# Building the convolution's diagonal weights on GpSimd, and taking eight heads as one group in the state passes

## The diff under test

The multiplication that builds the diagonals is issued on GpSimd instead of VectorE, with the same operands and the same two buffers. In state passes layer 1 takes all eight heads as one group: eight forget projections, the eight value projections, one chain over 8x512 columns, eight sets of transposes. In full passes the groups of four and their buffers stay.

```diff
             def build_diag(idx):
...
-                P.op("dve", lambda e: e.tensor_tensor(
+                P.op("pool", lambda e: e.tensor_tensor(
                     dg, ident.unsqueeze(1).to_broadcast([128, 31, 128]),
                     DWW[:, j, :].unsqueeze(2).to_broadcast([128, 31, 128]), ALU.mult),
                     reads=[ident, DWW[:, j, :]], writes=[dg])
...
+            GS = 8 if mode == "state" else 4
+            NG = 8 // GS
...
+            if mode == "full":
...
+                FL = P.buf([8, 512], F32)
+                Fb = FL[:, 0:4, :]
+                Lb = FL[:, 4:8, :]
+            else:
+                Fb = P.buf([8, 512], F32)
+                Lb = P.buf([8, 512], F32)
+            Cb = P.buf([GS, 520], F32)
+            khat = P.buf([GS, 512], BF16)
...
-                for hg in range(2):
-                    hs = list(range(hg * 4, hg * 4 + 4))
+                for hg in range(NG):
+                    hs = list(range(hg * GS, hg * GS + GS))
...
-                    dg = dec[:, hg * 4:hg * 4 + 4, :]
+                    dg = dec[:, hg * GS:hg * GS + GS, :]
                     if mode == "state":
-                        dg2 = dec[:, hg * 4:hg * 4 + 4, 0:4]
+                        dg2 = dec[:, hg * GS:hg * GS + GS, 0:4]
                         L2 = Lb.rearrange("p h (c l) -> p h c l", l=128)
-                        w.tt(L2, Ce2.to_broadcast([128, 4, 4, 128]),
+                        w.tt(L2, Ce2.to_broadcast([128, GS, 4, 128]),
                              Cb[:, :, 8:520].rearrange("p h (c l) -> p h c l", l=128), ALU.subtract)
```

More of the change, by code:

```diff
@@ L592, in build_program @@
             salloc_reset()
-            qt = P.buf([8, 512], BF16)
-            kt = P.buf([8, 512], BF16)
+            GS = 8 if mode == "state" else 4
+            NG = 8 // GS
             kTt = P.buf([4, D], BF16)
             itok = P.buf([4, D], BF16)
[L597 to L604, removed]
+            if mode == "full":
+                qt = P.buf([8, 512], BF16)
+                kt = P.buf([8, 512], BF16)
+                o32 = P.buf([8, 512], F32)
+                og = P.buf([8, T], BF16)
+                SG = P.buf([8, 512], BF16)
+                FL = P.buf([8, 512], F32)
[6 more added lines that the diff above has]
+            khat = P.buf([GS, 512], BF16)
             dec = P.buf([8, 8], F32)
             scb = P.buf([8, 128], BF16)
-            P.op("dve", lambda e: e.memset(Cb[:, :, 0:8], 0.0), writes=[Cb[:, :, 0:8]])
+            P.op("dve", (lambda cz: lambda e: e.memset(cz, 0.0))(Cb[:, :, 0:8]), writes=[Cb[:, :, 0:8]])
             for sbk in range(2):
@@ L644, in build_program @@
                     for i, h in enumerate(hs):
-                        P.op("dve", (lambda i: lambda e: e.tensor_tensor_scan(
-                            Cb[:, i, 8:520], ones512, Lb[:, i, :], 0.0, ALU.mult, ALU.add))(i),
+                        P.op("dve", (lambda co, li: lambda e: e.tensor_tensor_scan(
+                            co, ones512, li, 0.0, ALU.mult, ALU.add))(Cb[:, i, 8:520], Lb[:, i, :]),
                             reads=[ones512, Lb[:, i, :]], writes=[Cb[:, i, 8:520]])
@@ L655, in build_program @@
                     if mode == "full":
-                        w.tt(Lc, Cc, Cs.to_broadcast([128, 4, 8, 64]), ALU.subtract)
-                    dg = dec[:, hg * 4:hg * 4 + 4, :]
+                        w.tt(Lc, Cc, Cs.to_broadcast([128, GS, 8, 64]), ALU.subtract)
+                    dg = dec[:, hg * GS:hg * GS + GS, :]
                     if mode == "state":
-                        dg2 = dec[:, hg * 4:hg * 4 + 4, 0:4]
+                        dg2 = dec[:, hg * GS:hg * GS + GS, 0:4]
                         L2 = Lb.rearrange("p h (c l) -> p h c l", l=128)
-                        w.tt(L2, Ce2.to_broadcast([128, 4, 4, 128]),
+                        w.tt(L2, Ce2.to_broadcast([128, GS, 4, 128]),
                              Cb[:, :, 8:520].rearrange("p h (c l) -> p h c l", l=128), ALU.subtract)
@@ L691, in build_program @@
                         w.copy("act", kTt[:, :, h * 128:(h + 1) * 128], ptb4)
-                if sbk == 0:
+                if sbk == 0 and mode == "full":
                     dump("qt_%d" % m, qt, BF16); dump("kt_%d" % m, kt, BF16)
@@ L741, in build_program @@
                         w.copy("act", o32[:, b_ * 4:(b_ + 1) * 4, pr * 128:(pr + 1) * 128], pv)
-                dump("o32_%d_%d" % (sbk, m), o32)
                 if mode == "state":
```

## What the kernel has to compute

```python
# layer 0, convolution half
a = a_val * jax.nn.sigmoid(a_gate)
a = lax.conv_general_dilated(a, dw_w[:, None, :], window_strides=(1,),
        padding=[(CONV_WIDTH - 1, 0)], feature_group_count=D_CONV, ...) + dw_b
a = jax.nn.silu(layernorm(a, ln_g, ln_b))
...
# layer 1
q, f_raw, i, g = jnp.split(h @ w_in, 4, axis=-1)
f = lb + (1.0 - lb) * jax.nn.sigmoid(f_raw)
log_f = jnp.log(f); k = 1.0 - f
bc = jnp.cumsum(log_f in chunks)
def step(S, (qt, kt, vt, bt)):
    ...                                     # o from scores, vt and S
    b_last = bt[:, :, -1:, :]
    S = exp(b_last) * S + einsum('bhsk,bhsv->bhkv', kt * exp(b_last - bt), vt)
```

## Baseline

| what | before |
|---|---|
| time, median of 2 runs | 3367.97 us (3367.09 to 3368.85) |
| time of the profiled execution | 3366.57 us |
| its span, slowest core (core 7) | 3365.0 us |
| spans of the eight cores | 3341.3 to 3365.0 us |
| PE busy | 2710.6 us (81%) |
| DVE busy | 1237.4 us (37%) |
| ACT busy | 944.0 us (28%) |
| POOL busy | 560.0 us (17%) |
| diagonal build (DVE, line 531) | 32 times, 136.8 us |
| prefix scans (DVE, line 645) | 64 times, 73.0 us |
| chain of waits that ended last, by engine | PE 69%, DVE 12%, ACT 9%, DMA 5%, issue 4% |

### Profiler output for the unedited kernel

How to read it: one execution, slowest core, us unless ns; L and a number is a source line. 1 busy time by engine, 2 the same in 40 slices (tenths; PEclk the granted TensorE clock), 3 DMA queues, 4 the chain that set the end, 5 groups by cost and what they waited for, 6 DMA issues and landing times.

```text
span 3365.0 us, 40238 instructions; the slowest of 8 cores (3341.3 to 3365.0 us)
## 1 busy us (share of the span) xinstructions
PE 2710.6 (81%) x14304; PEld 1312.1 (39%) x14304; DVE 1237.4 (37%) x1575; ACT 944.0 (28%) x1444; POOL 560.0 (17%) x625
## 2 busy tenths in 40 slices
PE   6779995587999549699975669986879996567997
PEld 3334444333344434234443334434324433432443
DVE  2642124454221544531145552112642114554112
ACT  3231113413210433321044432104232114443111
POOL 1012122001221210122121202110012113111210
PEclk9889997698999768899986869996989998778998
DMA  6057788214678661368695926783156779563764
GB/s 98 1 51 74 66 92 75 59 14 47 61 74 88 59 87 14 29 61 83 59 90 47 89 26 65 68 77 111 10 51 63 68 77 91 51 60 38 76 60 85
DMA packets 720432, 209.95 MB, mean 62 GB/s; under 512 B 713328, under 2 KB 713584, under 8 KB 720240
## 3 DMA queue, kind: packets, MB, share of 16 engines
q0 software_dynamic: 712320, 179.87, 57.0%
q1 hardware_dynamic: 7920, 27.50, 2.4%
HBM read 378.77 MB, written 8.39 MB: 115 GB/s over the span
## 4 chain that ended last, share of the span: by engine, by line
PE 69%; DVE 12%; ACT 9%; DMA 5%; issue 4%; DVEq 0%; ACTq 0%; SPq 0%; POOLq 0%
PE PS L253 67%; ACT SB L270 6%; DVE SB L273 5%; DVE SB L284 3%; DMA SB<-ffn_w 3%; PE PS L257 2%; DVE SB L645 2%; DMA SB<-xp 2%; ACT SB L288 2%; ACT L270 1%; DVE SB L531 1%; DVE SB L280 1%; DVE SB L290 1%; DMA SB<-hg_w_in 0%; DMA y<-SB 0%
## 5 line engine op out<-in xcount | busy, mean ns | idle before, releaser
L253 PE MATMUL PS<-SB 128*128 128x512 bf16 (+3 forms) x13632 | 2592.7, 350 | 325.1 <-ACT SB L270 108.3
L253 PEld LDWEIGHTS PS<-SB 128*128 128x128 bf16 (+1 forms) x13632 | 1215.0, 101 | 1686.2 <-issue 568.3
L270 ACT ACTIVATE SB<-SB 128x512 bf16<-128x512 f32 (+7 forms) x469 | 328.6, 749 | 788.2 <-DVE SB L273 424.7
L273 DVE TENSOR_TENSOR SB<-PS,SB 128x512 bf16<-128x512 f32 (+1 forms) x376 | 247.6, 668 | 806.5 <-PE PS L253 787.0
L270 ACT ACTIVATE SB<-PS 128x512 f32<-128x512 f32 (+2 forms) x476 | 270.3, 582 | 927.6 <-PE PS L253 907.5
L293 POOL DMA_DIRECT2D SB<-ffn_w x312 | 295.2, 947 | 1351.1 <-PE PS L253 1325.4
L273 DVE TENSOR_TENSOR SB<-SB,PS 128x512 f32<-128x512 f32 x288 | 194.0, 686 | 541.9 <-PE PS L253 537.4
L257 PE MATMUL PS<-SB 128*128 128x128 f32 (+1 forms) x672 | 129.5, 353 | 324.0 <-DVE SB L273 213.7
L273 DVE TENSOR_TENSOR SB<-SB 128x512 f32<-128x512 f32 (+12 forms) x325 | 279.9, 885 | 150.9 <-ACT SB L270 112.6
L284 DVE SCALAR_TENSOR_TENSOR SB<-SB 128x512 bf16<-128x512 f32 (+3 forms) x336 | 219.2, 721 | 231.2 <-ACT SB L270 229.1
L293 POOL DMA_DIRECT2D SB<-hg_w_in x192 | 170.3, 892 | 510.7 <-PE PS L253 379.6
(11 more groups left out here) (19 smaller groups left out, 106.6 us busy)
## 6 DMA issues: line engine op xcount, KB each, us to landing
SB<-ffn_w POOLq DMA_DIRECT2D x264, 256.0 KB, 5.0
SB<-hg_w_in POOLq DMA_DIRECT2D x192, 256.0 KB, 7.7
SB<-ffn_w POOLq DMA_DIRECT2D x48, 704.0 KB, 8.7
SB<-xp SPq DMA_DIRECT2D x36, 512.0 KB, 4.1
SB<-cp_w_in POOLq DMA_DIRECT2D x48, 256.0 KB, 7.1
SB<-cp_w_out POOLq DMA_DIRECT2D x32, 256.0 KB, 8.6
y<-SB SPq DMA_DIRECT2D x16, 512.0 KB, 2.6
SB<-hg_w_out POOLq DMA_DIRECT2D x16, 256.0 KB, 5.5
```

Of the source, the lines that this page charges most:

```text
L253: self.P.op("pe", lambda e: e.matmul(out, lhsT, rhs, start=start, stop=stop, skip_group_check=skip), reads=[lhsT, rhs], writes=[out])
L270: self.P.op("act", lambda e: e.activation(out, in_, func, **kw), reads=rd, writes=[out])
L273: self.P.op(eng, lambda e: e.tensor_tensor(out, a, b, op), reads=[a, b], writes=[out])
```

## Forecast, written ahead of the run

TensorE, waiting for VectorE, was taken to bound the kernel; -20 us (VectorE relieved), +14 us (builds stretched) and -18 us (merged chains) gave -24 us: 3344 us, 8 times in 10 between 3310 and 3400 us.

## Measured

Run time went up by 4.5%.

The changed kernel takes 3518.99 us (median of 9 runs) against 3367.79 us for the kernel before on the same chip. The ratio is 1.0452, with a 95% interval of 1.044 to 1.0464. That is slower by 4.5%, about 152 us. On both chips some executions were disturbed (the cores of a die at a lower clock, the time some per cent longer); the ratios, and the times of the experiments, leave those out.

A forecast was written before the change was run, and what follows sets the result against it.

The forecast's parts named there:

- That TensorE sets the pace and waits there for VectorE: Convolution and state passes: TensorE sets the pace; a convolution group takes about 8.75 us, 1.46 us of it waiting for a cast.
- The build's length on GpSimd: Convolution: each diagonal build takes about 8.9 us on GpSimd against 8.75 us a group, so it just fits or falls short.
- the allowance for contention: Convolution: if VectorE's work alongside stretches GpSimd's builds, 3 to 4 us a pass are lost, 14 us in all.
- The relief of VectorE: Convolution: builds leaving VectorE give back 2 us at the fifth group, 3 us at the sixth; 5 us a pass, 20 in all.
- The merged chains: State passes: one merged wait of about 27 us replaces 15.30 and 16.16 us, saving 4.5 us four times, 18 us.
- The way to the slower side: Convolution: builds of about 15 us beside VectorE, 6 us late on four groups in each of four passes, give about 3436 us.

## Looking back

### Why the prediction was wrong

The main cause of the measured outcome: while GpSimd runs its two-input build, VectorE's cast from SBUF (0.43 us alone) and its instructions with two SBUF operands do not proceed, and TensorE waits for one of them, the cast of the convolution's result to bf16. The cast's busy time rose from 13.9 to 152.3 us, TensorE's wait in front of a group from 1.46 to 7.4 us, and the convolution from 77.4 to 117.8 us a pass. With the build alone put back on VectorE the kernel took 0.9989 of the time before. With the build left on GpSimd and only the cast read from PSUM, which passes beside a build in 0.75 us, the loss fell from 4.5% to 1.5%.

The Trainium skill describes this on the page "SBUF — State Buffer", section "SBUF: two separate sides": GpSimd shares a pair of ports with VectorE instructions in a two-port mode, or with two SBUF inputs where GpSimd's instruction reads SBUF as the build does, and whoever starts first has the pair for a whole instruction. The traces agree: every held cast ended about 0.28 us behind a build's end, a cast with two SBUF inputs took 6.56 us, and with each build cut in two a held product ended 0.54 us behind the first half, while the second was under way. The other direction agrees too: a half build that started with 0.59 us of a product still to run took 3.84 us instead of 3.40 us.

Point by point:

- **That TensorE sets the pace and waits there for VectorE** was right, and it is why the hold costs time: in the convolution the cast is what TensorE waits for last in every group but the fifth.
- **The build's length on GpSimd** was forecast as about 8.9 us, just as long as a group. It was 6.82 us. GpSimd idled about 10 us ahead of most builds, and no wait of TensorE was ended by GpSimd, so no build came late. This length was oversized, and it was the wrong thing to fear. The Trainium skill's "GPSIMD Engine Reference", section "Instruction dispatch", which the prediction named beside it for about 2.5 cycles an element, was read there as near 8.9 us; the measured 6.82 us decides.
- **The step that failed** was the allowance for contention: the prediction let VectorE's work stretch the builds, gave that 3 to 4 us a pass, 14 us in all, and put nothing for VectorE's own instructions being held. The direction was the reverse. The builds kept their 6.8 us, and VectorE's work waited for them. Six casts a pass are held; TensorE's extra waiting was 30.5 us in the first pass.
- **A second cost was not in the sum at all.** Behind waits of 7.4 us the granted clock of a group fell from 1.00 to 0.72, and its first matmuls ran at the 1.2 GHz level instead of 2.4 GHz: 33 matmuls took 9.7 to 10.0 us instead of 7.29 us, 10.8 us of TensorE's time in the first pass. Together the two make 41.3 us there, and about 160 us in four passes. The measured loss is 152 us; the difference was not taken apart.
- **The relief of VectorE**, 5 us a pass, did not come about. The wait in front of the fifth group went from 6.96 to 6.65 us only, because the pooling sums still stand ahead of its releaser, as the prediction said. The wait at the sixth group, where 3 us were to come back, rose from 4.81 to 7.40 us, since the cast that ends it was held.
- **The merged chains** did in the chain itself what was forecast: one wait of 26.4 us against about 27 us, in place of 15.30 and 16.16 us. (The prediction's own terms, 15.30 us and 12.4 to 13.3 us more, add up to 27.7 to 28.6 us, so its 4.5 us saved was more than they give; 5.0 us was measured.) With this half of the change alone the mean span of the eight cores fell by 12.7 us, but the slowest core, which is what counts, moved by -0.1% (interval -0.3% to +0.1%), 4 us at best estimate in place of 18 us. Part of what is missing shows in the slowest core's trace, where weights came 1.84 and 3.58 us late, sixteen of them now being used back to back. Why the slowest core keeps so little of what the others gain stays open.
- **The way to the slower side** that the prediction named, late builds of 15 us, would have given 3436 us. It wasn't what happened: the builds were short and none came late.

### What to carry to other kernels

When work goes from VectorE to GpSimd, ask not only how long it takes there, but which VectorE instructions will run beside it and whether something waits for them: with one 6.8 us instruction on GpSimd, a 0.43 us cast on the critical path took 6.3 us. Give GpSimd short instructions, since VectorE was held only until the running one ended (with each build cut in two the kernel took 3466.69 us instead of 3518.99, on another chip, and in part because the first half could start earlier). Or keep the VectorE instruction that the path waits for in a form that was seen to pass (a PSUM source here). A busy row that has become ten times longer, on an engine that was relieved of work, was a wait in disguise here: compare its end with the ends on the other engine.

### What the runs showed of the hardware that was not expected

- A two-input product on GpSimd over 128x3968 fp32 with bf16 out took 6.82 us, 1.72 ns a column, 1.6 times VectorE's 4.29 us.
- The hold does not depend on how short the held instruction is: two 16-column products that take 0.45 us took 7.07 us when a build had started 0.10 us before.
- It depends on where the operands lie: with a PSUM source and a per-partition scalar the cast took 0.75 us beside a build. Products of a PSUM and an SBUF operand kept their 0.69 us next to the first two builds of a pass.
- Each engine waited for the other's running instruction, and the one with the longer instructions lost less by it. With each build cut in two, two half builds of about 3.5 us beside seven products of 0.69 us took 7.50 us instead of 6.96 us, while the products took 11.31 us instead of 4.89 us; two of the products were held.
- An idle time of 4.29 us cost as much of TensorE's clock as one of 7.40 us: 33 matmuls took 10.02 us behind it (granted clock 0.72) and 10.04 us (0.72); behind 1.46 us they took 7.29 us (1.00).
- The profile books the hold as the held instruction's own duration, and not as idle time in front of it.
